# A bidirectional encoder block on eight cores: order of blocks 5 to 7 and of the first two tiles back, first weights in float32, first half's values by VectorE

**Trace summary.** One profiled execution on the slowest core, in us unless ns is written; L12 is line 12 of the kernel. 1 busy time (PEld: TensorE's weight loads), 2 busy tenths in 40 slices (PEclk: granted clock), 3 DMA queues, 4 the chain that ended last, 5 costly groups with the idle time before them and its releaser, 6 DMA issues.

```text
span 811.7 us, 16316 instructions; the slowest of 8 cores (803.6 to 811.7 us)
## 1 busy us (share of the span) xinstructions
PE 693.9 (85%) x5260; PEld 434.7 (54%) x5260; DVE 406.2 (50%) x842; ACT 387.6 (48%) x682; POOL 304.1 (37%) x355
## 2 busy tenths in 40 slices
PE   3788888898979888788888569999999999999686
PEld 2544454555545545445557346666565666666352
DVE  3323323212244776746745544555565655555663
ACT  2344737476566756557454234334344334444231
POOL 2522525243344316334254033333444433343462
PEclk9989999999999999999999889999999999999998
DMA  8741859295675983886968873656544544556411
GB/s 174 84 141 58 163 145 165 60 170 106 136 177 138 182 216 105 163 183 96 202 157 171 160 158 86 163 137 142 151 130 121 115 140 127 140 134 149 137 53 78
DMA packets 92114, 111.93 MB, mean 138 GB/s; under 512 B 46640, under 2 KB 64944, under 8 KB 91008
## 3 DMA queue, kind: packets, MB, share of 16 engines
q1 hardware_dynamic: 81904, 98.04, 47.5%
q0 software_dynamic: 10128, 12.86, 13.3%
HBM read 78.73 MB, written 34.88 MB: 140 GB/s over the span
## 4 chain that ended last, share of the span: by engine, by line
PE 46%; issue 15%; DVE 15%; POOL 9%; DMA 7%; ACT 4%; SPq 1%; DVEq 1%; another core or an unknown queue 0%; POOLq 0%; ACTq 0%
PE ps_mm L1456 11%; PE ps_mm L1665 8%; PE ps_mm L1622 7%; PE ps_mm L1472 6%; POOL sb_tt L938 3%; DMA SR_s<-sb_sr 3%; DVE sb_bs L1341 2%; PE ps_bb L1562 2%; DVE sb_cs L1321 2%; DVE sb_tt L1361 2%; DMA sb_c<-C_s 2%; PE ps_pd L1574 2%; DMA sb_xt<-xl 2%; POOL sb_vaf L876 1%; PE ps_mm L1610 1%
## 5 line engine op out<-in xcount | busy, mean ns | idle before, releaser
L1456 PE MATMUL ps_mm<-sb_ut,sb_w_mx 128*128 128x512 bf16 (+1 forms) x512 | 123.2, 389 | 5.1 <-ACT sb_ut L1015 1.6
L1321 DVE SCALAR_TENSOR_TENSOR sb_cs<-sb_cs,sb_gd,ps_pd 128x514 f32<-128x514 f32 x112 | 83.7, 747 | 31.8 <-PE ps_pd L1574 28.2
L1093 ACT ACTIVATE sb_cb<-sb_cs,sb_gd 128x514 bf16<-128x514 f32 x120 | 85.2, 717 | 18.8 <-DVE sb_cs L1321 17.8
L1472 PE MATMUL ps_mm<-sb_mxt,sb_cd 128*128 128x512 bf16 x320 | 83.8, 398 | 9.3 <-DVE sb_sr L1292 5.8
L1456 PEld LDWEIGHTS ps_mm<-sb_ut,sb_w_mx 128*128 128x128 bf16 x512 | 49.7, 100 | 61.8 <-issue 12.6
L938 POOL TENSOR_TENSOR sb_tt<-sb_tt,sb_c 128x1024 f32<-128x1024 f32 x15 | 32.0, 2131 | 128.1 <-DVE sb_tt L1361 128.1
L1189 DVE SCALAR_TENSOR_TENSOR sb_xn<-sb_xt,sb_ssr,sb_g_in 128x1024 bf16<-128x1024 f32 x32 | 49.6, 1550 | 52.6 <-POOL sb_ssr L833 52.2
L1039 ACT ACTIVATE sb_mxt<-ps_mm 128x512 bf16<-128x512 f32 (+1 forms) x64 | 37.8, 595 | 74.8 <-PE ps_mm L1456 74.7
L1112 ACT ACTIVATE sb_px<-ps_mm 128x512 bf16<-128x512 f32 x34 | 20.3, 597 | 109.4 <-PE ps_mm L1610 109.4
L1050 ACT ACTIVATE sb_ctb<-ps_mm,sb_sm 128x512 bf16<-128x512 f32 x64 | 44.0, 693 | 47.2 <-PE ps_mm L1472 46.9
L1665 PE MATMUL ps_mm<-sb_w_out,sb_ym 128*128 128x512 bf16 x256 | 60.4, 379 | 3.6 <-POOL sb_ym L946 3.1
(11 more groups left out here) (174 smaller groups left out, 1342.6 us busy)
## 6 DMA issues: line engine op xcount, KB each, us to landing
sb_xt<-xl SPq DMA_DIRECT2D x32, 512.0 KB, 5.3
sb_oo<-xl SPq DMA_DIRECT2D x16, 512.0 KB, 7.7
out<-sb_oo SPq DMA_DIRECT2D x15, 512.0 KB, 2.9
HF_s<-sb_hf SPq DMA_DIRECT2D x14, 512.0 KB, 8.6
sb_hf<-HF_s SPq DMA_DIRECT2D x14, 512.0 KB, 7.6
VAR_s<-sb_var SPq DMA_DIRECT2D x16, 257.0 KB, 4.9
UT_s<-sb_ut SPq DMA_DIRECT2D x8, 512.0 KB, 5.4
C_s<-sb_ctb SPq DMA_DIRECT2D x4, 1024.0 KB, 11.6
```

What stands on the lines that cost most here:

```text
L1093: e.activation(out=k.CB[T % 2][h][:, :, :], in_=k.CS[h][:, :, :], func=AF.Copy, scale=k.GD[:, T - 16, 4 * d + h:4 * d + h + 1]).then_inc(s ...
L1321: op = e.scalar_tensor_tensor(out=k.CS[h][:, :, :], in0=k.CS[h][:, :, :], scalar=scale, in1=k.PD[:, :, 0:257], op0=ALU.mult, op1=ALU.add)
L1456: op = e.matmul(ps[:, 0:n], lhsT=k.WMX[:, kc, cc * 128:(cc + 1) * 128], rhs=k.UT[b % 2][:, kc, 2:2 + n], start=(kc == 0), stop=(kc == 7))
L1472: op = e.matmul(ps[:], lhsT=k.CD[:, cc * 5 + j, :], rhs=k.MXT[b % 2][:, cc, j:j + 512], start=(j == 0), stop=(j == 4))
```

**Timings so far.**

- time, median of 3 (us): 812.29
- the profiled execution: time, span of its slowest core (us): 813.04, 811.7
- spans of the eight cores (us): 803.6 to 811.7
- TensorE busy: 693.9 us, 85%
- VectorE, ScalarE, GpSimd busy: 406.2, 387.6, 304.1 us
- moved by DMA: 111.93 MB, 138 GB/s
- chain that ended last, by engine: TensorE 46%, issue 15%, VectorE 15%, GpSimd 9%, DMA 7%, ScalarE 4%

**Reference program.**

```
u = rms_norm(x, norm_in_g)                                # x: (4, 4096, 1024) float32
pool_x, pool_z, m_x, m_z = split(u @ w_in, 4)             # 1024 columns each
y_pool = pool_mixer(pool_x) * silu(pool_z)                # centred window means, then a 256x256 map per group
c = silu(depthwise_conv5(m_x));  q, k = blockdiag4(c);  v = blockdiag4(m_x)
log_i, log_f = gates(q, k, v)                             # 4 heads of 256, two directions
h = mlstm(q, k, v, log_i, log_f) + the same run backwards # chunks of 128, a 256x256 state per head
y_m = (head_norm(h) * mh_norm_w + skip_w * c) * silu(m_z)
out = rms_norm(x + concat(y_pool, y_m) @ w_out, norm_out_g)
```

**Modification.** The four column blocks of the `mx` weights are loaded as float32 in the queue of x, and rounded to bf16 by ScalarE (the first), VectorE (the second) and GpSimd (two); before, GpSimd's own queue rounded them on the way. In the first half VectorE multiplies the values by their weights as it takes them out of PSUM (before: a copy by ScalarE, a product by GpSimd). Some small inputs are joined, and ScalarE's first table is loaded at the start. The order from block 5 on to tile 30 back now comes from a run of five queues of steps against a clock of four engines and of the PSUM banks; the first two tiles back and the rest of bulk 14 are among them. Tile 30's transposed c is taken from SBUF, and has no load of its own; the other transposed loads have a semaphore of their own.

```diff
-        out += [(2.0, [("suf", b)]), (0.8, [("gc", b), ("gz", b)]), (1.0, [("gx", b)])]
+        out += [(3.4, [("suf", b)]), (0.8, [("gc", b), ("gz", b)]), (1.0, [("gx", b)])]
...
-LENGTH = {"mx": 1.73, "conv": 1.08, "q": 0.25, "gate": 1.6, "gc": 0.7, "vt": 0.22, "cT": 0.45, "S": 0.45, "B": 0.67, "U": 0.25,
-          "px": 1.73, "pz": 1.75, "mz": 1.75, "band": 0.35}
+WINDOW = 0.2
...
+ON_PE = {"mx": 2.0, "conv": 1.25, "q": 0.3, "gate": 1.7, "gc": 0.7, "vt": 0.4, "cT": 0.65, "S": 0.8, "B": 0.8, "U": 0.4,
+         "px": 2.0, "pz": 2.0, "mz": 2.0, "band": 0.4, "hT": 0.65, "wo": 3.9}
+OFF_PE = {"mx": ("act", 0.65), "conv": ("act", 0.75), "q": ("dve", 0.75), "vt": ("act", 0.7), "S": ("dve", 0.65), "px": ("act", 0.65),
+          "pz": ("act", 0.65), "mz": ("act", 0.65), "band": ("dve", 0.75), "gb1": ("dve", 0.3), "gexp": ("act", 0.4), "gln": ("act", 0.4),
+          "gz": ("dve", 0.5), "gx": ("act", 1.2), "X": ("dve", 0.85), "cb": ("act", 0.8), "dn": ("dve", 0.65), "hf": ("dve", 0.75),
+          "ho": ("dve", 0.55), "cTa": ("act", 0.7), "cTd": ("dve", 0.65), "va1": ("pool", 4.8), "bn": ("dve", 2.3), "rs": ("pool", 1.0),
+          "nm": ("dve", 0.2), "hn": ("act", 2.4), "ymt": ("dve", 1.3), "sct": ("pool", 2.2), "ym": ("pool", 4.4), "oo": ("dve", 0.75),
+          "xn": ("dve", 1.45), "xstat": ("act", 1.3), "halo": ("pool", 0.3)}
+
+
+class Clock:
...
+    def ready(self, st):
+
+        t = max([self.done.get(n, self.summed.get(n, 0.0)) for n in self.inputs(st) if n[0] != "pz"] + [0.0])
+        if st[0] == "U":
+            t = max(t, self.pd)
+        elif st[0] == "B":
+            t = max(t, self.bb)
+        elif st[0] in ON_PE:
+            t = max(t, self.banks[0])
+        return t
+
+    def run(self, st):
+        kind, done = st[0], self.ready(st)
+        if kind in ON_PE:
+            self.at["pe"] = done = max(done, self.at["pe"]) + ON_PE[kind]
+            self.summed[st] = done = done + 0.15
+            if kind == "U":
+                self.pd = 1e9
+            elif kind == "B":
+                self.bb = 1e9
+            elif mm_drain(st):
+                self.banks = self.banks[1:] + [done + 1.0]
+        if kind in OFF_PE:
+            engine, time = OFF_PE[kind]
+            done = max([done, self.at[engine]] + [self.done.get(n, self.summed.get(n, 0.0)) for n in self.inputs(st)]) + time
+            self.at[engine] = done
+            if kind in ON_PE:
+                self.banks[-1] = done + 0.1
+            self.done[st] = done + 0.1
+            if kind == "S":
+                self.at[engine] += 0.65
...
+    fill += spread(3.92, 0.7, bulk_list(14)[8:])
+    scan += [(4.0, [("ldx", 30), ("ldx", 29), ("ldc", 30), ("ldqv", 30)])] + spread(4.0, 0.32, scan_list(1, 31))
+    scan += [(4.32, [("ldc", 29), ("ldqv", 29), ("ldh", 29), ("ldct", 29)])] + spread(4.32, 0.36, scan_list(1, 30))
+    heads += spread(4.33, 0.35, fa_list(31))
...
+    while any(queues):
+        first = min(q[0][0] for q in queues if q)
+        open_heads = []
+        for n, q in enumerate(queues):
+            if q and q[0][0] <= first + WINDOW and allowed(q[0][1]):
+                open_heads.append((q[0][0], wait_of(q[0][1]), n))
+        idle = min(w for _, w, _ in open_heads)
+        _, _, n = min((at, w, n) for at, w, n in open_heads if w <= idle + 0.1)
+        for st in queues[n].pop(0)[1]:
+            clock.run(st)
...
+    steps = [("xdma", 0), ("wmx", 0)] + [("xdma", x) for x in range(1, 5)] + [("wmx", j) for j in range(1, 4)]
+    steps += [("gdiag",), ("cd", 0), ("cd", 1), ("xstat", 0), ("grow", 0), ("grow", 1)]
+    steps += [s for f in folds[:5] for s in f] + [("xstat", 1), ("wca", 0), ("fold", 0), ("fold", 1)]
...
+    steps += [("foldev",), ("wcd", 1), ("wcp", 2), ("wcp", 3)]
...
+        elif kind == "wmx":
+            j = a[0]
+            e.dma_start(out=k.WST[j][:, :, :], in_=k.w_mx[j, :, :, :]).then_inc(s[f"c_wmx{j}"], 16)
...
+def ct_of(lane, k, T):
+
+    if T == 31:
         lane.after("act", "cTa", 31)
-        return k.QTB[1][:, 3, :, :], k.VAR[1], k.CT[3], k.SR
-    lane.wait_ge(f"ldqv{T % 2}", 64 * ((31 - T) // 2 + (1 - T % 2)))
-    return k.Q3[T % 2], k.VA3[T % 2], k.CT3[T % 2], k.ST[T % 2]
+        return k.CT[3]
+    if T == 30:
+        lane.after("dve", "cTd", 30)
+        return k.CT[2]
+    lane.wait_ge(f"ldct{T % 2}", 16 * ((31 - T) // 2))
+    return k.CT3[T % 2]
...
                 pool.wait_ge("cst1", 32)
-            else:
-                pool.wait_ge(f"ldqv{T % 2}", 64 * ((31 - T) // 2 + (1 - T % 2)))
+            elif T <= 29:
+                pool.wait_ge(f"ldct{T % 2}", 16 * ((31 - T) // 2))
...
-    load_w_mx(pool, k, w_in_v, 0)
...
+        elif kind == "wcp":
+            j = a[0]
+            pool.wait_ge(f"c_wmx{j}", 16)
+            round_w_mx(e, k, j).then_inc(s["pool_wcp"], 1)
...
             pool.after("act", "gx", T // 4)
-            pool.after("act", "vt", T, 1)
             vaf_free(pool, T)
             if T < 16:
-                e.tensor_copy(out=k.VAF[i][:, :, 256:257], in_=k.W1[:, i, :].unsqueeze(2))
-                e.tensor_tensor(out=k.VAF[i][:, :, 0:256], in0=k.VAF[i][:, :, 0:256], in1=k.W1[:, i, :].unsqueeze(2).broadcast_to([128, 4, 256]),
-                                op=ALU.mult).then_inc(s["pool_va"], 1)
-            else:
+                e.tensor_copy(out=k.VAF[i][:, :, 256:257], in_=k.W1[:, i, :].unsqueeze(2)).then_inc(s["pool_va"], 1)
+            else:
+                pool.after("act", "vr", T, 1)
...
+def round_w_mx(e, k, j):
+
+    return e.tensor_copy(out=k.WMX[:, j, :, :], in_=k.WST[j][:, :, :])
...
+    e.activation(out=k.JUNK[:, 0:4], in_=k.MH[:], func=AF.Square).then_inc(s["act_table"], 1)
...
+            e.activation(out=k.WMX[:, 0, :, :], in_=k.WST[0][:, :, :], func=AF.Copy).then_inc(s["act_wca"], 1)
...
+            round_w_mx(e, k, 1).then_inc(s["dve_wcd"], 1)
...
+        elif kind == "vt" and a[0] < 16:
+            T, half = a
+            heads = slice(2 * half, 2 * half + 2)
+            dve.after("pe", "vt", T, half)
+            dve.after("act", "gx", T // 4)
+            vaf_free(dve, T)
+            e.tensor_tensor(out=k.VAF[T % 4][:, heads, 0:256], in0=mm(dve, k, kind, *a)[:].rearrange("p (h e) -> p h e", e=256),
+                            in1=k.W1[:, T % 4, heads].unsqueeze(2).broadcast_to([128, 2, 256]), op=ALU.mult).then_inc(s["dve_vt"], 1)
...
-            pe.wait_ge(f"c_wmx{cc // 2}", 16)
+            pe.after(*(("act", "wca", 0), ("dve", "wcd", 1), ("pool", "wcp", 2), ("pool", "wcp", 3))[cc // 2])
...
-                _, va, ct, _ = qv_of(pe, k, T)
+                _, va, _ = qv_of(pe, k, T)
+                ct = ct_of(pe, k, T)
```

More of the change, by code:

```diff
@@ L183, in needs @@
     return []
-def scan_blocks():
[L189 to L196, removed]
+ON_PE = {"mx": 2.0, "conv": 1.25, "q": 0.3, "gate": 1.7, "gc": 0.7, "vt": 0.4, "cT": 0.65, "S": 0.8, "B": 0.8, "U": 0.4,
+         "px": 2.0, "pz": 2.0, "mz": 2.0, "band": 0.4, "hT": 0.65, "wo": 3.9}
@@ new lines, with __init__, inputs @@
+class Clock:
+    def __init__(self):
+        self.at = {"pe": 0.0, "act": 0.0, "dve": 0.0, "pool": 0.0}
+        self.summed, self.done = {}, {}
+        self.banks, self.pd, self.bb = [0.0] * 4, 0.0, 0.0
+    def inputs(self, st):
+        kind, a = st[0], st[1:]
+        b = a[0]
+        if kind == "wld":
+            return []
+        if kind in ("S", "B", "U", "X", "cb", "dn"):
+            d, T = a[0], a[1]
+            before = T - 1 if d == 0 else T + 1
+            if kind == "S":
+                return [("q", T // 4, 7)]
+            if kind == "B":
+                return [("cb", d, before, 2 * a[2] + 1)] + ([("S", 0, T), ("va", T)] if d == 0 else [("S", 0, 31)])
+            if kind == "U":
+                return [("va", T), ("cTa" if T % 2 else "cTd", T)]
+            if kind == "X":
+                return [("U",) + a, ("cb", d, before, a[2])]
+            return [("X",) + a] if kind == "cb" else [("B",) + a]
+        return {"mx": [("xtr", min(4 * b + 4, 31))], "conv": [("mx",) + a, ("halo", b)], "q": [("conv",) + a], "gate": [("conv", b, 7)],
+                "gb1": [("gate", b)], "gexp": [("gb1", b)], "gln": [("gexp", b)], "gc": [("gln", b)], "gz": [("gc", b)], "gx": [("gz", b)],
+                "cT": [("conv", b // 4, 7)], "vt": [("mx", b // 4, 7)], "cTa": [("cT", b)], "cTd": [("cT", b)],
+                "va1": [("vt", b, 1), ("gx", b // 4)], "hf": [("dn", 0) + a], "ho": [("dn", 1, b, a[-1] // 2)], "bn": [("ho", b, 3)],
+                "rs": [("bn", b)], "nm": [("rs", b)], "hn": [("nm", b)], "hT": [("hn", b)], "ymt": [("hT", b)], "ym": [("ymt", b), ("sct", b)],
+                "band": [("px", 2 * b - 1, 1), ("pz",) + a], "xn": [("xstat", b)], "xtr": [("xn", b)]}.get(kind, [])
+    def ready(self, st):
[12 more added lines that the diff above has]
+            self.summed[st] = done = done + 0.15
+            if kind == "U":
+                self.pd = 1e9
[10 more added lines that the diff above has]
```

(128 more changed lines are left out.)

34 lines of the change are left out of this document (15 added, 19 removed).

**Effect.** The kernel now needs 1.2% less time.

| | before | after |
|---|---|---|
| time, median of 4 (us) | 812.88 | 803.02 |
| ratio, 95% interval | | 0.9878, 0.9851 to 0.9905 |
| the profiled execution: time, span of its slowest core (us) | 813.04, 811.7 | 802.69, 801.6 |

A forecast was written before the change was run, and what follows sets the result against it. TensorE was taken to bound the kernel, busy 693.9 of 811.7 us. First half 8, turn 8, blocks 5 to 7 3 and start 1 summed to 20 us, so 792 us; 8 times in 10 between 777 and 809.

The forecast's parts named there:

- the likeliest class: Whole kernel: faster by over 2%, chance 0.60; within 2% had 0.36, slower 0.04.
- First half: 60 to 250 us: about 6 of 8.1 us waiting for values and 2 of 5.4 for sums come back, 8 us.
- my first sentence: Whole kernel: TensorE, busy 693.9 of 811.7 us, bounds it; time falls only where its idle time or low clock goes.
- Start: 20 to 40 us, TensorE busy 15.0 of 20: x tiles 1 to 4 come behind one weight load, 1 us at most.
- Blocks 5 to 7: TensorE waits 10.8 us for VectorE's read of the result bank; a better order hides part, 3 us.
- Turn: 450 to 490 us: tile 30's transposed load (4.5 us wait) dropped; half of 13.2 idle us and some clock return, 8 us.
- The strongest way to a loss: Blocks 1 to 7: VectorE drains PSUM late; late weights hold block 0; all 20 us lost, 815 us. Slower by over 2%: 0.04.

**Why the prediction was right in direction and half in size.**

The main cause: the changed kernel is 9.9 us faster because the start and the first half (blocks 0 to 3) gain 18 us, most of it by the values on VectorE, while the new order of blocks 5 to 7 and of the turn (tiles 31 and 30 back), which was forecast to gain 11 us, costs 12 us. With all of the change but its order the kernel took 789.01 us (ratio to the kernel before 0.9733, against 0.9878 for the whole change). With the values put back on ScalarE and GpSimd it took 815.2 us (1.0073). With one load of the new order issued earlier, that of u for tiles 28 and 29, it took 790.95 us (0.9771): by the middle values that load alone is 8.7 of the 12 us.

The 803 us lie inside the stated range, 777 to 809, but the likeliest class, faster by over 2%, did not come. All but the order gained 22 us by its ratio; that this is near the 20 forecast for everything is luck, since the start and the first half had 9 of those 20.

- **First half, forecast 8 us: right, mis-sized.** I counted on part of two rows of waits, 8.1 us for the values and 5.4 us for the sums ahead of the gate matmul. These did what was forecast: they fell to 3.0 and 1.8 us, 8.7 us back. But from the first projection of block 1 to that of block 4 the kernel got 15.2 us shorter (128.6 to 113.4). The term that was mis-sized is the clock, which my first sentence named and this sum left out: on the slowest core the same matmuls took 107.1 us of busy time instead of 112.9, at a granted clock of 1.00 instead of 0.96. Other waits gave little (idle time there fell by 9.8 us in all, on the slowest core). With the values put back on ScalarE and GpSimd this stretch took 123.1 us, so the values made about 10 of the 15.2, and the whole kernel was 15.8 us slower. The other 5 us were not tried alone; the wait for the sums stayed at 1.8 us there, so the later place of the gate matmul is the likely source of most of them.
- **Start, forecast 1 us at most: too low.** The first projection starts 3.2 us earlier (3.8 to 4.0 us in the runs that left this part alone). x's second tile is at ScalarE at 14.3 instead of 18.6 us, though a 1 MB weight load now stands ahead of it; the DMA engines moved 249 GB/s in the first 20 us instead of 175, at the same share of 0.85. Rounding costs little: 1.89 us on ScalarE, 1.21 on VectorE, 1.89 and 2.77 us on GpSimd. This part was not run alone.
- **Blocks 5 to 7, forecast 3 us from a better order: the named wait did shrink, and the stretch still grew.** TensorE's waits for VectorE to read the PSUM banks of the scan's outputs went from 10.8 to 4.0 us. But from the scores of tile 16 to the outputs of tile 31 forward the kernel took 202.0 us instead of 193.4. The step that failed: I judged the order by the engines' waits that it would shorten, and noted that its model lacked the score stores, but did not ask which loads a step would now meet earlier. A `px` step came ahead of the scan of tile 28 and waited 7.5 us (4.8 to 7.5 over the cores) for a load of u that took 15.6 us and was issued some 8 us before. With that load issued some 7 us earlier, counted from the scores of tile 27, this stretch took 191.4 us, 2 us less than before the change, and the whole kernel 8.7 us less: once the load is in time, the order gains there 2 of the 3 us forecast.
- **Turn, forecast 8 us: wrong.** I counted the 4.5 us wait for tile 30's transposed load as gone, and half of the idle time with it. Two things were wrong in that. The 4.5 us stood on the slowest core alone; on the other seven that wait was 0.5 to 2.1 us. And the tile's other loads landed only 1.2 us before its outputs began (median), so dropping the transposed load could give back little more than that. I had written that the other loads still queue, and priced it as "not all of it"; in fact they set the end. In the new order they landed later, 15.6 instead of 12.3 us after tile 31 back began, and TensorE had finished its bulk work there after 7.7 instead of 12.4 us, so it waited 12.6 us (median of the cores 8.1). From tile 31 back to tile 30 back the kernel took 16.8 us instead of 13.3; by tile 28 back the turn had cost 1.5 us instead of gaining 8. The gap also cost clock: 0.50 for the ten us after it on the slowest core. The two 512 KB loads of x ahead of tile 30's loads are 1.5 to 2 us of the wait, by the medians of two runs with them moved behind. Why the loads land later is open.
- **The strongest way to a loss** was to be VectorE, with the values as well, draining PSUM late. It didn't come: VectorE is busy for 58.5 of the 140 us from 60 to 200, and TensorE's waits for the values fell. Nor did the late weights hold block 0, which started 3.2 us earlier.

A rival was that blocks 5 to 7 and the turn are limited by the DMA engines, so that an earlier start there is lost with any order. It fell: with all of the change but its order, the lead over the kernel before was 20.3 us at the scores of tile 16, 20.0 at tile 30 back and 20.3 at the end.

The Trainium skill, "DMA: Bandwidth & Descriptors", section "Queues, rings and completion order", says that each DMA engine takes turns between the queues that have work for it. The trace agrees so far as it shows both queues served in one stretch: from 370 to 400 us SyncE's queue took 59.0% of the DMA engines' time and GpSimd's, which brought weights, 25.7%. The turns themselves no run here shows.

**What to carry to other kernels.**

An order made by a model of the engines moves loads' readers as well: put the loads into the model with their landing time in that stretch, or issue each load at the first moment that its buffer is free. Price a change to a stage by its clock as well as by the waits that carry the changed tile's name: here the waits gave back 8.7 us, as forecast, and the clock 5.8 more. Look at a wait on all cores before it goes into a sum. And where one of several loads of a tile is dropped, look for the landing of the others before its wait is counted as gone.

**What the runs showed of the hardware that was not expected.**

- 512 KB on SyncE's queue took from 3.4 us (stores of the output) to 10.0 us (the residual's x) to landing, by the medians of the changed kernel. The one load of u for tiles 28 and 29, where the DMA engines were nearly full (share 1.01 and 1.07 from 360 to 385 us), took 13.7 to 16.0 us over the cores behind two 1 MB stores of its own queue, and 9.7 to 15.8 us ahead of them.
- GpSimd's rounding of 128x2048 float32 to bf16 took 1.89 us, as long as ScalarE's (1.89), and 2.77 us once; VectorE's took 1.21 us.
